# Attention: probabilities scaled on GpSimd, turned by plain transposes, pipeline one block longer

## The edit

The diagonal is gone. GpSimd multiplies the probabilities in place by the reciprocal, one instruction for each head of a block, and TensorE turns them with a plain transpose, which waits for each head by itself. Denominators (VectorE), the copies of the turned probabilities (ScalarE) and the scores (TensorE) run one block further apart: probabilities(i-2), turned(i-2), score(i+3). The tiles `scores` and `stat` get a fourth buffer; the two pairs of score banks in PSUM stay two. GpSimd's splitting of weights is cut into parts so that attention stands in its program at the right place.

```diff
--- before.py
+++ after.py
@@ -287,11 +287,11 @@
         hg_inverse = at("hg_inverse", MX + 28 * KB, [2, SEQ])
 
         va_tok = at("va_tok", MX, [4, P])
-        scores = [at(f"scores{i}", MX + 2 * KB * (8 + i), [2, 2 * P]) for i in range(3)]
+        scores = [at(f"scores{i}", MX + o * KB, [2, 2 * P]) for i, o in enumerate((16, 18, 20, 24))]
         probs_t = [at(f"probs_t{i}", MX + 2 * KB * (3 + i), [2, 2, P]) for i in range(2)]
         mask_r = at("mask_r", MX + 22 * KB, [2 * P], F32R)
         ident_r = at("ident_r", MX + 23 * KB, [P], F32R)
-        stat = [at(f"stat{i}", MX + 14 * KB + 64 * i, [7, 2]) for i in range(3)]
+        stat = [at(f"stat{i}", MX + 14 * KB + 64 * i, [7, 2]) for i in range(4)]
 
         ln_sq = at("ln_sq", MX + 44 * KB, [2, SEQ])
         sg_tok = ln_sq[:, :, :].rearrange("p g (n f) -> p (g n) f", f=2 * P)
@@ -365,8 +365,6 @@
         ple_hi = at("ple_hi", DYN + 20 * KB, [PLE_T, SEQ], F32R)
         ple_lo = at("ple_lo", DYN + 24 * KB, [PLE_T, SEQ], F32R)
 
-        diagonal = [at(f"diagonal{i}", DYN + 92 * KB + KB * i, [2, P]) for i in range(2)]
-
         ident = table[:, C_ID:C_ID + P]
         ones = table[:, C_ONE:C_ONE + P]
         blk64 = table[:, C_BLK:C_BLK + P]
@@ -379,6 +377,7 @@
         mix_bank = bank[5:]
         rot_bank = [bank[i] for i in (2, 7, 4, 7, 6)]
         turn_bank = [norm_bank, mix_bank[2]]
+        score_bank = [banks[:, b:b + 2, 0:2 * P] for b in (2, 0)]
         inv_post = banks[:, 4:6, 0:HALF]
         y_normed = banks[:, 4:6, HALF:SEQ]
         mod_bank = [bank[i] for i in (0, 1, 2, 3, 6, 7)]
@@ -504,6 +503,20 @@
                 low_parts(upto)
 
             low_parts(WHOLE_UNITS + SLOTS * -(-(units_at("out1", 0) + 1 - WHOLE_UNITS) // SLOTS))
+
+            def attention(layer):
+
+                for i in range(16):
+                    w0, st = P if i % 4 == 0 else 0, stat[i % 4]
+                    pool.wait_ge(*after("att_probs", (layer, i)))
+                    for e in range(2):
+                        sc = scores[i % 4][:, e, w0:]
+                        pool.tensor_tensor(sc, sc, st[:, 6, e:e + 1].broadcast_to([P, 2 * P - w0]), ALU.mult)\
+                            .then_inc(*done("att_scaled", (layer, i, e)))
+
+            for layer in range(DEPTH):
+                low_rounds(first_block["out2", layer] // UNIT + 2)
+                attention(layer)
             low_rounds(units)
         def mix1(t):
             return zf[:, t] if t < FT4 else zs[:, t - FT4]
@@ -680,12 +693,12 @@
 
                 def exps(i):
                     w0 = P if i % 4 == 0 else 0
-                    st, sc = stat[i % 3], scores[i % 3]
+                    st, sc = stat[i % 4], scores[i % 4]
                     act.wait_ge(*after("att_shift", (layer, i)))
-                    if i >= 3:
-                        act.wait_ge(*after("att_turned", (layer, i - 3)))
+                    if i >= 4:
+                        act.wait_ge(*after("att_turned", (layer, i - 4)))
                     for e in range(2):
-                        act.activation(sc[:, e, w0:], bank[2 - 2 * (i % 2) + e][:, w0:2 * P], ACT.Exp, bias=st[:, 1, e:e + 1],
+                        act.activation(sc[:, e, w0:], score_bank[i % 2][:, e, w0:], ACT.Exp, bias=st[:, 1, e:e + 1],
                                        scale=SCALE, accum_out=st[:, 3, e:e + 1])
                     act.activation(st[:, 4], st[:, 2], ACT.Exp).then_inc(*done("att_exp", (layer, i)))
 
@@ -699,11 +712,11 @@
                     act.wait_ge(*after("att_o", (layer, t)))
                     mix_high(layer, 4 + t, mix_bank[t % 2][:])
 
-                for i in range(16 + 2):
+                for i in range(16 + 3):
                     if i < 16:
                         exps(i)
-                    if 1 <= i <= 16:
-                        turned(i - 1)
+                    if 2 <= i <= 17:
+                        turned(i - 2)
                     if i == 0:
                         hgrn_norm(layer)
                         value_tokens()
@@ -711,8 +724,8 @@
                         gating_high(layer, i - 2)
                     elif i in (7, 10):
                         hgrn_high(layer, (i - 7) // 3)
-                    if i >= 5 and (i - 5) % 4 == 0:
-                        heads_out((i - 5) // 4)
+                    if i >= 6 and (i - 6) % 4 == 0:
+                        heads_out((i - 6) // 4)
 
 
             def gating_gelu(layer):
@@ -1305,12 +1318,12 @@
             def attention(layer):
                 def shifts(i):
                     t, w0 = i // 4, P if i % 4 == 0 else 0
-                    st = stat[i % 3]
+                    st = stat[i % 4]
                     sink = par2[:, layer, P2_SINK + 2 * t:P2_SINK + 2 * t + 2]
                     v.wait_ge(*after("att_scores", (layer, i)))
-                    if i >= 3:
-                        v.wait_ge(*after("att_turned", (layer, i - 3)))
-                    v.tensor_reduce(st[:, 0], banks[:, 2 - 2 * (i % 2):4 - 2 * (i % 2), w0:2 * P], AX.X, ALU.max)\
+                    if i >= 4:
+                        v.wait_ge(*after("att_turned", (layer, i - 4)))
+                    v.tensor_reduce(st[:, 0], score_bank[i % 2][:, :, w0:], AX.X, ALU.max)\
                         .then_inc(*done("att_shift", ("att_max", (layer, i))))
                     v.wait_ge(*after("att_shift", ("att_max", (layer, i))))
                     v.scalar_tensor_tensor(st[:, 1], st[:, 0], -SCALE, sink, ALU.mult, ALU.min)\
@@ -1319,20 +1332,17 @@
                     v.tensor_tensor(st[:, 2], st[:, 1], sink, ALU.subtract).then_inc(*done("att_shift", (layer, i)))
 
                 def probabilities(i):
-                    st = stat[i % 3]
+                    st = stat[i % 4]
                     v.wait_ge(*after("att_exp", (layer, i)))
                     v.tensor_tensor(st[:, 5], st[:, 3], st[:, 4], ALU.add).then_inc(*done("att_probs", ("att_den", (layer, i))))
                     v.wait_ge(*after("att_probs", ("att_den", (layer, i))))
                     v.reciprocal(st[:, 6], st[:, 5]).then_inc(*done("att_probs", (layer, i)))
-                    v.wait_ge(*after("att_probs", (layer, i)))
-                    v.tensor_tensor(diagonal[i % 2][:, :, :], ident.unsqueeze(1).broadcast_to([P, 2, P]),
-                                    st[:, 6].unsqueeze(2).broadcast_to([P, 2, P]), ALU.mult).then_inc(*done("att_scaled", (layer, i)))
-
-                for i in range(16 + 3):
+
+                for i in range(16 + 4):
                     if i < 16:
                         shifts(i)
-                    if 1 <= i <= 16:
-                        probabilities(i - 1)
+                    if 2 <= i <= 17:
+                        probabilities(i - 2)
                     if i == 0:
                         rotate(layer, 3)
                     elif i < 4:
@@ -1343,8 +1353,8 @@
                         mix_low(layer, (i - 5) // 2, z[:, 8 + (i - 9) // 2])
                     elif i in (12, 13):
                         mix_low(layer, i - 12, hg_o[:, i - 12])
-                    if i >= 6 and (i - 6) % 4 == 0:
-                        mix_low(layer, 4 + (i - 6) // 4, mix_bank[(i - 6) // 4 % 2][:])
+                    if i >= 7 and (i - 7) % 4 == 0:
+                        mix_low(layer, 4 + (i - 7) // 4, mix_bank[(i - 7) // 4 % 2][:])
 
             def gating_center(layer):
                 v.wait_ge(*after("sg_pe", ("ln_mean", layer)))
@@ -2071,17 +2081,16 @@
                     else:
                         pe.wait_ge(*after("z", (layer, IN_T - 1)))
                     w0 = P if n == 0 else 0
-                    b = 2 - 2 * (i % 2)
+                    dst = score_bank[i % 2]
                     for e in range(2):
                         s = slice(64 * e, 64 * e + 64)
-                        pe.matmul(bank[b + e][:, w0:2 * P], z[s, 14 + t, n * P:(n + 1) * P],
+                        pe.matmul(dst[:, e, w0:], z[s, 14 + t, n * P:(n + 1) * P],
                                   z[s, 12, (n - 1) * P + w0:(n + 1) * P], start=True, stop=False)
                     for e in range(2):
-                        mm = pe.matmul(bank[b + e][:, w0:2 * P], ident_r[:], mask_r[:, w0:2 * P], start=False, stop=True)
+                        mm = pe.matmul(dst[:, e, w0:], ident_r[:], mask_r[:, w0:2 * P], start=False, stop=True)
                     mm.then_inc(*done("att_scores", (layer, i)))
 
                 def turn_probs(i):
-                    pe.wait_ge(*after("att_scaled", (layer, i)))
                     if i == 0:
                         pe.wait_ge(*after("inverse", (layer, "hg", 1)))
                     elif i == 1:
@@ -2089,10 +2098,10 @@
                     if i >= 2:
                         pe.wait_ge(*after("att_pt", (layer, i - 2)))
                     for e in range(2):
+                        pe.wait_ge(*after("att_scaled", (layer, i, e)))
                         for k in range(1 if i % 4 == 0 else 0, 2):
```

(8 more changed lines are left out.)

## What the kernel has to compute

```python
s = jnp.einsum('bnqkgd,bnskd->bnkgqs', qb, kk).astype(jnp.float32) * (HEAD_DIM ** -0.5)
...
s = jnp.where(mask, s, MASK_VALUE)
m = jnp.maximum(jnp.max(s, axis=-1, keepdims=True), sink)
pr = jnp.where(mask, jnp.exp(s - m), 0.0)
denom = jnp.sum(pr, axis=-1, keepdims=True) + jnp.exp(sink - m)
o = jnp.einsum('bnkgqs,bnskd->bnqkgd', (pr / denom).astype(v.dtype), vv)
```

## Baseline

| what | value |
|---|---|
| time, median of 3 runs (lowest to highest) | 2667.46 us (2665.55 to 2667.69) |
| the profiled execution's own time | 2666.55 us |
| its span in the trace | 2664.8 us |
| busy share of the span: TensorE, VectorE, ScalarE, GpSimd | 97%, 42%, 37%, 47% |
| busy in 1120 to 1140 us (layer 0's attention): TensorE, VectorE, ScalarE, GpSimd | 20.00, 18.10, 14.75, 0.00 us |
| TensorE's granted clock in that stretch | 1.00 |
| one diagonal (L1328, 128x256), mean of 32 | 0.425 us |
| layer 0: first score to first `out2` matmul | 1104.8 to 1149.40 us |
| layer 0: last maximum (L1313) to first `out2` matmul | 1143.42 to 1149.40 us |

### Profiler output for the unedited kernel

How to read it: one execution, slowest core, us unless ns; L and a number is a source line. 1 busy time by engine, 2 the same in 40 slices (tenths; PEclk the granted TensorE clock), 3 DMA queues, 4 the chain that set the end, 5 groups by cost and what they waited for, 6 DMA issues and landing times.

```text
span 2664.8 us, 33593 instructions
## 1 busy us (share of the span) xinstructions
PE 2590.1 (97%) x12418; PEld 2087.1 (78%) x12418; DVE 1122.3 (42%) x1711; ACT 994.7 (37%) x1478; POOL 1248.8 (47%) x1632
## 2 busy tenths in 40 slices
PE   6999999999999999999999999999999999999997
PEld 3788777778888887778888877888878777888886
DVE  6688766534221048735221046222018655222015
ACT  5233323534223244444332245332234465222334
POOL 1233467555555544235555454555544315555543
PEclk9999999999999999999999999999999999999999
DMA  7222211232332322122333332333322202333332
GB/s 274 72 64 87 67 37 40 73 110 80 101 97 91 107 90 67 41 64 89 102 95 95 95 95 87 95 95 101 96 87 79 70 26 87 97 100 96 95 97 76
DMA packets 63814, 234.24 MB, mean 88 GB/s; under 512 B 7360, under 2 KB 8000, under 8 KB 63168
## 3 DMA queue, kind: packets, MB, share of 16 engines
q1 hardware_dynamic: 61056, 222.33, 26.7%
q10 hardware_dynamic: 2624, 10.00, 1.1%
HBM read 230.00 MB, written 2.10 MB: 87 GB/s over the span
## 4 chain that ended last, share of the span: by engine, by line
PE 90%; DVE 6%; issue 2%; ACT 1%; POOL 1%; DMA 0%; ACTq 0%; DVEq 0%; SPq 0%; POOLq 0%
PE banks L1939 22%; PE banks L1929 22%; PE banks L1930 22%; PE banks L2306 2%; PE banks L2312 2%; PE banks L2307 2%; PE banks L2004 1%; PE banks L2094 1%; PE banks L2427 1%; PE banks L2376 1%; PE banks L2378 1%; PE banks L2377 1%; DVE banks L1157 1%; POOL wlo L445 1%; PE banks L1960 1%
## 5 line engine op out<-in xcount | busy, mean ns | idle before, releaser
L445 POOL TENSOR_TENSOR wlo<-raw,whi 128x256 fp32r<-128x256 f32 x1584 | 1168.7, 770 | 1343.9 <-ACT whi L536 1343.7
L1929 PE MATMUL banks<-xhi,whi 128*128 128x512 f32 x1920 | 753.6, 393 | 1.9 <-DVE z L1833 1.9
L1930 PE MATMUL banks<-xhi,wlo 128*128 128x512 f32 x1920 | 748.5, 390 | 0.0
L1939 PE MATMUL banks<-xlo,whi 128*128 128x512 f32 x1952 | 736.1, 393 | 0.9 <-DVE xlo L1165 0.8
L536 ACT ACTIVATE whi<-raw 128x1024 fp32r<-128x1024 f32 x396 | 415.3, 1053 | 348.4 <-PE banks L1939 337.7
L1939 PEld LDWEIGHTS banks<-xlo,whi 128*128 128x128 f32 x1952 | 367.5, 189 | 82.3 <-issue 3.8
L1929 PEld LDWEIGHTS banks<-xhi,whi 128*128 128x128 f32 x1920 | 361.0, 188 | 81.3 <-DVE z L1833 2.8
L1930 PEld LDWEIGHTS banks<-xhi,wlo 128*128 128x128 f32 x1920 | 360.9, 188 | 75.9 <-issue 1.9
L1135 DVE TENSOR_TENSOR sq_sum<-sq_sum,tmp 128x512 f32<-128x512 f32 x108 | 84.3, 780 | 464.6 <-ACT tmp L558 464.6
L1929 PE MATMUL banks<-act_hi,whi 128*128 128x512 f32 x704 | 274.2, 390 | 0.0
L1939 PE MATMUL banks<-act_lo,whi 128*128 128x512 f32 x704 | 274.2, 390 | 0.0
(11 more groups left out here) (442 smaller groups left out, 3184.9 us busy)
## 6 DMA issues: line engine op xcount, KB each, us to landing
raw<-in_stream SPq DMA_DIRECT2D x396, 512.0 KB, 3.5
ada_raw<-in_stream SPq DMA_DIRECT2D x24, 512.0 KB, 4.9
h<-in_x ACTq DMA_DIRECT2D x2, 2048.0 KB, 9.1
out<-h SPq DMA_DIRECT2D x4, 512.0 KB, 2.6
ctx_raw<-in_ctx ACTq DMA_DIRECT2D x1, 1024.0 KB, 13.4
dft_t<-in_dft_t ACTq DMA_DIRECT2D x1, 1024.0 KB, 4.9
ple_raw<-in_ple ACTq DMA_DIRECT2D x2, 512.0 KB, 3.6
mixpar<-in_mixpar ACTq DMA_DIRECT2D x2, 384.0 KB, 3.8
```

The source lines that it names most:

```text
L445: piece = pool.tensor_tensor(wlo[:, i, s], raw[:, i, s], whi[:, i, s].bitcast(F32), ALU.subtract)
L1929: pe.matmul(acc[acc_of[t]][:], whi[:, u % SLOTS, i], x_h, start=(k == 0), stop=False, skip_group_check=split)
L1930: pe.matmul(acc[acc_of[t]][:], wlo[:, u % SLOTS, i], x_h, start=False, stop=False, skip_group_check=split)
L1939: mm = pe.matmul(acc[acc_of[t]][:], whi[:, u % SLOTS, i], x_l, start=False, stop=(k == k_tiles - 1), skip_group_check=leading and m < leads)
```

## Measured

Change in run time: +0.39%.

The changed kernel takes 2678.14 us (median of 5 runs, 2674.7 to 2679.3) against 2667.46 us before. The ratio is 1.0039, with a 95% interval of 1.0027 to 1.0051: the difference of the medians is 10.7 us, slower. The forecast was 2666.0 us, with 2672 as the upper end of its range.

The account below looks back on a forecast made before the run. The chain through VectorE's reciprocal and GpSimd was to bound attention, 4.7 us for two blocks. About 1.7 us won, less 1 us at the ends, left 0.5 to 1 us a layer, 1.5 for both: 2666.0 us, range 2660 to 2672.

Parts of the forecast that it names:

- The term for GpSimd in the chain: Attention loop: GpSimd's two 128x256 multiplications, 0.77 or 0.52 us each at other instructions' rates, taken as 0.60, 1.2 us for both.
- TensorE sets the pace before, and no longer after: Middle of attention: TensorE's 2.55 us turn sets the pace before; after, it waits for GpSimd, which waits for VectorE's reciprocal.
- The loop takes 4.7 us for two blocks: Attention loop: 1.36 us maximum to reciprocal, 1.2 GpSimd, 0.25 last transposes, 1.76 values to next maximum, 0.15 hand-overs.
- 2.35 us a block against 2.55 before: Attention loop: some 0.15 us a block won after short blocks are counted in, about 1.7 us over eleven blocks.
- Transposes save 0.54 us a full block: TensorE in attention: turning the probabilities falls from 0.99 us to about 0.44 us by starts; a short block loses half.
- The ends cost 1 us: Ends of attention's pipeline: GpSimd's multiplications stand between the last reciprocal and the last turn, counted at 1 us.
- The strongest way to the other side: Attention: GpSimd beside busy VectorE over 0.85 us a multiplication, another microsecond at the end; slower by over 0.2%: chance 0.17.
- The longer pipeline costs only at its ends: Attention: the longer pipeline was charged at its ends, 1 us, leaving a net gain of 0.5 to 1 us a layer.

## Afterwards

### Why the prediction was wrong

Two steps failed. The term for GpSimd in the chain that it found was too small: 1.20 us for a block's two multiplications, where they took 1.55 us, so the chain was forecast at 4.7 us for two blocks and measured 5.17. And the clock of TensorE was a term that it put at nothing without a reason: it fell to half in both attentions, at a price of at least about 4 us. The first turned the forecast gain into a loss, of about 5 us with the ends; the second took the time past 2672 us.

The main cause of the measured outcome is the order of VectorE's loop with GpSimd behind it: the reciprocal of block i-2, which waits for nothing of its own, stands behind the maximum of block i, for which VectorE must wait; GpSimd waits for the reciprocal, and TensorE, in program order, waits for GpSimd before it may issue the next score. Putting the reciprocal in front of the maximum, and nothing else, took the changed kernel from 2678.14 to 2662.86 us, 15.3 us less and 4.3 us under the kernel before. In layer 0 VectorE's waits for scores went from 10.3 to 0.9 us with it, and TensorE's for GpSimd from 6.2 to 1.3 us. The fallen clock, itself a result of those waits, is at least about 4 us of the loss: with four useless transposes a block put into the waits, the clock stayed at full in both attentions and the time was 2674.02 us.

Point by point:

- *TensorE sets the pace before, and no longer after; the chain from the newest maximum through the old reciprocal and GpSimd does.* Right, and the step that mattered. The timeline shows it; the swap, and a run in which GpSimd multiplied only 8 columns of each head and left out most of the scaling (2662.22 us), confirm it.
- *The loop takes 4.7 us for two blocks.* Too short: it is 5.17 us. Maximum to reciprocal was 1.35 us as forecast (1.36), and values to the next maximum 1.77 us (1.76). GpSimd took 1.55 us instead of 1.20, and from its end to the values it was 0.42 us instead of 0.25; the other hand-over was 0.08 us, where 0.15 had been allowed for all. GpSimd's term was the mis-sized one. It had been taken between the rates of two other GpSimd instructions of the kernel before, 0.77 us for a piece of the weight split and 0.52 us for as many columns of a long product with a broadcast operand. The undisturbed pair is 1.18 us, close to the 1.20, but in the loop each full block's first multiplication started under a VectorE instruction and took 0.98 to 1.07 us.
- *2.35 us a block against 2.55 before, so 0.15 us a block is won after short blocks are counted in.* Too much allowed, but the smaller error. 2.55 us is a full block; with the short one (the first of each head pair) the kernel before takes 23.86 us for ten, 2.39 each, because TensorE's limit is a sum and every short block shortens it. A chain that passes every second block is not such a sum: with blocks i and i-2 in the same chain, the short blocks' maxima, scores and multiplications all fall into the even chain, and the odd one, with only a short block's values in it (0.22 us less), sets the pace. That gives 2 x 5.17 - 0.22 = 10.12 us for four blocks. The trace agrees: the maxima of blocks 11, 13 and 15 start at 1136.62, 1141.57 and 1146.74, 4.95 and 5.17 us apart, and the scores at 1135.44 and 1145.56 are 10.12 us apart, against 9.60 before. By the same working the forecast 4.7 us would have given 2.3 us a block, a gain of hardly 1 us a layer in place of 1.7. So of the 0.28 us a block between the forecast gain of 0.15 and the measured loss of 0.13, the short blocks make some 0.05 and the size of the chain the rest; it was the size that turned the sign.
- *Transposes save 0.54 us a full block.* Less: in the kernel with the reciprocal in front, where they hardly wait, they take 0.55 to 0.65 us from their start to the values' start, against 0.99, so 0.34 to 0.44 us are saved.
- *The ends cost 1 us.* Right for layer 0: from the last maximum to `out2` it is 7.05 us against 5.98. In layer 1 it is 8.23 us, with a fall of the clock inside it.
- *The strongest way to the other side: GpSimd disturbed, 5.2 us for two blocks, 2672 us.* The mechanism and its size came true, though it was given too small a chance. At 2.53 us a block against 2.39 (ten blocks, two layers: 2.8 us) and 1.07 us at each end it is 5 us, the 2672 us foretold. What is missing to 2678.14 us is 5.7 us. At least about 4 us of it is the clock, which wasn't thought of at all; in the profiled execution the two attentions are 9.4 us longer, 4.5 us more than those 5 us, with the clock down in both. The other 1 to 2 us are not placed. The two fastest of the five executions of the changed kernel had a mean granted clock of 0.992 and 0.991 and the other three 0.990 and 0.989, which points at the clock too. A change that makes TensorE wait a third of the time in places had to raise that question.
- *The longer pipeline costs only at its ends.* With the diagonal on VectorE and only the distances of the change, the kernel took 2671.83 us, 4.6 us over the kernel before, half of it in the loop. With GpSimd and the old distances it took 2671.75 us, 4.5 us over, but there the clock had fallen in layer 0, where the loop took 2.3 us more than in layer 1. How far either price would be left with the reciprocal in front of the maximum, and how they add up to 10.7 us, was not measured.

### What to carry to other kernels

When an engine's loop is pipelined further apart, look at the order within one turn: the old block's work must stand in front of the new block's, or it still waits for the new block's input and the added distance buys nothing. Find the chain that goes once round all engines, add it up from rows with the link that the change puts in, and compare it with the mean of the limiting engine over long and short blocks, not with a full block; short blocks help a sum but not the one chain they don't lie on. Then ask whether the waits are enough to lower TensorE's clock, since that charges them twice. Take its price from the time too: behind the second attention here a fallen clock cost nothing that could be seen.

### What the runs showed of the hardware

GpSimd's multiplication of a block's two heads (each 128x256) takes 1.18 us or 1.55 us, and what VectorE does at that moment decides. Timeline of the kernel after, the first two lines by a window that cuts off the second multiplication, the last two from the end of attention:

```profile
1137.89 0.67 DVE L1185 TENSOR_TENSOR xlo<-z,xhi 128x512 fp32r<-128x512 f32 x1
1138.05 0.98 POOL L514 TENSOR_TENSOR scores<-scores,stat 128x256 f32<-128x256 f32 x1 [1.95 <-DVE stat L1339]
...
1148.17 1.18 POOL L514 TENSOR_TENSOR scores<-scores,stat 128x256 f32<-128x256 f32 x2 [2.01 <-DVE stat L1339]
1148.20 0.69 DVE L1185 TENSOR_TENSOR xlo<-banks,xhi 128x512 fp32r<-128x512 f32 x1
```

The VectorE instruction of the first line reads two operands from SBUF and ends at 1138.56; the multiplication that started under it took 0.98 us instead of 0.59. The one at 1148.20 reads one operand from PSUM and disturbed nothing. It goes the other way too: in the kernel with the reciprocal in front of the maximum GpSimd was first, kept 1.19 us, and VectorE's 128x2 instructions under it took up to 0.54 us instead of 0.16.

```profile
1127.25 1.19 POOL L514 TENSOR_TENSOR scores<-scores,stat 128x256 f32<-128x256 f32 x2 [1.77 <-DVE stat L1339]
1127.54 0.34 DVE L1329 SCALAR_TENSOR_TENSOR stat<-stat,par 128x2 f32<-128x2 f32 x1
...
1127.92 0.54 DVE L1332 TENSOR_TENSOR stat<-stat,par 128x2 f32<-128x2 f32 x1
```

The Trainium skill says so, on the page "Advanced Engine Details and Errata", section GPSIMD Details: GpSimd shares an interface with VectorE and conflicts with instructions that have two inputs in SBUF. The traces agree, with 0.98 against 0.59 us.

The multiplication cut to 8 columns a head still took 0.36 us for two, and 0.74 us beside such an instruction, so a small GpSimd instruction isn't saved from it.

Transposes were enough to keep TensorE's clock up: with four more a block, put where it had waited for GpSimd, it stayed at 1.00 in both attentions, where it had been 0.96 and 0.87. The Trainium skill, "TensorE: Matmul & The Clock Gate", Part 4: PE-mode transpose, says that they don't count as busy in the same way. This run doesn't bear that out, and the measurement decides.
